# Feed-forward weights loaded by halves, with a second set of sums in the fourth quarter

**Trace summary.** The page is one execution under the profiler, slowest core; times in us unless marked ns, Lnnn a source line. Parts: engine busy times, 40 slices in busy tenths (PEclk is TensorE's granted clock), DMA queues, the critical chain, the costliest instruction groups (busy, mean ns, idle before and its releaser), DMA issues.

```text
span 2803.9 us, 34346 instructions
## 1 busy us (share of the span) xinstructions
PE 2789.1 (99%) x13154; PEld 2329.8 (83%) x13154; DVE 2219.1 (79%) x2554; ACT 1485.1 (53%) x1747; POOL 14.5 (1%) x20
## 2 busy tenths in 40 slices
PE   9999999999999999999999999999999999999998
PEld 8888888888898888888888888888888888888887
DVE  6869757865565888889888877687799888889885
ACT  5544545554544555555455555755655555555564
POOL 0000000000000000000000000000000000000000
PEclk9999999999999999999999999999999999999999
DMA  7546355555545555655655558543665656565654
GB/s 250 202 155 199 112 182 190 186 189 180 165 150 197 196 193 197 206 199 199 202 196 194 196 165 270 177 160 125 204 200 189 203 187 208 197 204 198 204 187 158
DMA packets 276010, 530.71 MB, mean 189 GB/s; under 512 B 8769, under 2 KB 32465, under 8 KB 275393
## 3 DMA queue, kind: packets, MB, share of 16 engines
q1 hardware_dynamic: 274864, 527.01, 56.6%
q0 software_dynamic: 752, 2.04, 0.2%
q10 hardware_dynamic: 288, 0.20, 0.0%
HBM read 527.12 MB, written 2.10 MB: 189 GB/s over the span
## 4 chain that ended last, share of the span: by engine, by line
PE 97%; DVE 1%; DMA 0%; ACT 0%; issue 0%; SPq 0%; DVEq 0%; ACTq 0%
PE ps L817 19%; PE ps L818 19%; PE ps L820 17%; PE ps L1373 10%; PE ps L1375 9%; PE ps L1374 9%; PE ps L826 2%; PE ps L902 1%; PE ps L901 1%; PE ps L900 1%; PE ps L845 1%; PE ps L846 1%; PE ps L850 1%; PE ps L1081 1%; PE ps L1367 1%; PE ps L1061 1%
## 5 line engine op out<-in xcount | busy, mean ns | idle before, releaser
L2450 DVE TENSOR_TENSOR w_lo<-raw,w_hi 128x2048 fp32r<-128x2048 f32 (+4 forms) x301 | 663.0, 2206 | 193.9 <-ACT w_hi L1683 193.1
L1683 ACT ACTIVATE w_hi<-raw 128x2048 fp32r<-128x2048 f32 (+4 forms) x301 | 555.1, 1849 | 259.5 <-DMA raw<-in_ff_w_down 107.4
L817 PE MATMUL ps<-w_hi,x_hi 128*128 128x512 f32 (+4 forms) x1760 | 679.1, 386 | 1.7 <-ACT z L1716 0.7
L818 PE MATMUL ps<-w_lo,x_hi 128*128 128x512 f32 (+4 forms) x1760 | 669.5, 380 | 0.0
L820 PE MATMUL ps<-w_hi,x_lo 128*128 128x512 f32 (+4 forms) x1536 | 582.7, 379 | 0.0
L817 PEld LDWEIGHTS ps<-w_hi,x_hi 128*128 128x128 f32 x1760 | 330.7, 188 | 62.6 <-issue 2.3
L818 PEld LDWEIGHTS ps<-w_lo,x_hi 128*128 128x128 f32 x1760 | 330.9, 188 | 58.6
L820 PEld LDWEIGHTS ps<-w_hi,x_lo 128*128 128x128 f32 x1536 | 288.4, 188 | 53.3
L2217 ACT ACTIVATE w_hi<-raw 128x1024 fp32r<-128x1024 f32 x156 | 164.9, 1061 | 278.4 <-DMA raw<-in_ff_w_up 144.7
L1373 PE MATMUL ps<-w_hi,x_hi 128*128 128x512 f32 x780 | 305.4, 392 | 0.1
L1375 PE MATMUL ps<-w_hi,x_lo 128*128 128x512 f32 x780 | 303.8, 389 | 0.0
(11 more groups left out here) (486 smaller groups left out, 4019.4 us busy)
## 6 DMA issues: line engine op xcount, KB each, us to landing
raw<-in_w_in SPq DMA_DIRECT2D x139, 1024.0 KB, 5.1
raw<-in_ff_w_gate SPq DMA_DIRECT2D x88, 1024.0 KB, 5.2
raw<-in_ff_w_up SPq DMA_DIRECT2D x88, 1024.0 KB, 5.3
raw<-in_ff_w_down SPq DMA_DIRECT2D x88, 1024.0 KB, 5.1
raw<-in_w_out SPq DMA_DIRECT2D x45, 1024.0 KB, 5.2
raw<-in_w_ple_gate SPq DMA_DIRECT2D x16, 1024.0 KB, 5.0
raw<-in_w_in SPq DMA_DIRECT2D x8, 696.0 KB, 4.3
raw<-in_w_in SPq DMA_DIRECT2D x8, 520.0 KB, 3.8
```

What stands on the lines that cost most here:

```text
L817: nc.tensor.matmul(o, x[0][:, k0 + c, s], hi[:, c, 0:width], start=first and c == 0, stop=False)
L818: nc.tensor.matmul(o, x[0][:, k0 + c, s], lo[:, c, 0:width], start=False, stop=False)
L1683: nc.scalar.activation(landed_part(w_hi, u, j), landed_part(raw, u, j), ACT.Copy).then_inc(hi_ready, 1)
L2450: V.tensor_tensor(landed_part(w_lo, u, j), landed_part(raw, u, j), landed_part(w_hi, u, j).bitcast(F32), ALU.subtract).then_inc(parts_read ...
```

**Old kernel.**

| what | value |
|---|---|
| median of 3 runs | 2804.95 us (2803.5 to 2806.48) |
| span of the profiled execution | 2803.9 us |
| mean granted TensorE clock | 0.999 |
| TensorE busy | 2789.1 us, 99% |
| VectorE busy | 2219.1 us, 79% |
| ScalarE busy | 1485.1 us, 53% |
| chain that ended last | TensorE 97%, VectorE 1% |

**Task.**

```python
D_FF = 5632
def swiglu(x, w_gate, w_up, w_down):
    return (jax.nn.silu(x @ w_gate) * (x @ w_up)) @ w_down
...
        u = rmsnorm_2(h, ff1_pre_g[i])
        h = h + 0.5 * rmsnorm_2(swiglu(u, ff1_w_gate[i], ff1_w_up[i], ff1_w_down[i]), ff1_post_g[i])
...
        u = rmsnorm_2(h, ff2_pre_g[i])
        h = h + 0.5 * rmsnorm_2(swiglu(u, ff2_w_gate[i], ff2_w_up[i], ff2_w_down[i]), ff2_post_g[i])
```

**Patch.** Gate, up and down units from the second block on are requested in two halves of 512 KB, and a first half is requested as soon as TensorE has used the first half of the unit that lay there. The order of requests in every quarter is gate's first half, up's first half, gate's second half, up's second half. In blocks 1 to 9 (counted from 0) the last two chunks of the fourth quarter have a set of sums as well; the weight sums have two places in turn. The sums of x for that set are made once in each feed-forward, during the first block (`half_x_sums`). ScalarE, VectorE and TensorE go through the quarters in a new order, and the down results lie in other banks. The core of the diff:

```diff
+    DOUBLE = 3
+    GROUPS = [(p, 0) for p in SUMMED] + [(DOUBLE, 1)]
+    NG = len(GROUPS)
...
+                def load_half(u, j, h, src):
+                    if h:
+                        sp.wait_ge(parts_used, u - (RAW - 1))
+                    else:
+                        sp.wait_ge(firsts_used, first_halves_used(no, u0, u - RAW))
+                    sp.dma_start(slot(j, UC, BW)[:, 2 * h:2 * h + 2],
+                                 src.rearrange("(k p) n -> p k n", p=P)).then_inc((first_landed, raw_landed)[h][j], 16)
+                def gate_and_up_halves(u, i):
+                    for j in range(4):
+                        by_half = ((0, 0), (1, 0), (0, 1), (1, 1))
+                        for m, h in by_half:
...
-            return 6 - 2 * j
+            return (6, 4, 6, 4)[j]
...
+                    if release and c == n // 2 - 1:
+                        m.then_inc(firsts_used, 1)
...
+                def summed_block(u, i):
...
+                    def gate_first(p):
+                        pe.wait_ge(parts_ready, u + (2 * p + 1))
+                        product_of(6, x(p, 0, 0), weights(p, 0, 0))
+                        product_of(2, x(p, 1, 0), weights(p, 0, 1)).then_inc(firsts_used, 1)
...
+                    def gate_second(p):
+                        pe.wait_ge(plain_ready, (s + p) * 2 + 1)
+                        product_of(6, x(p, 2, 0), weights(p, 0, 2))
+                        product_of(2, x(p, 3, 0), weights(p, 0, 3)).then_inc(parts_used, 1)
...
+                    gate_first(0)
+                    turn_hidden(i, 0)
+                    plain(0, 0)
+                    pe.wait_ge(added, i * 4 + a0)
+                    sums(0)
+                    pe.wait_ge(st_done, i * 2 + (turned_before[hname] + 2))
+                    up_first(0)
+                    plain(0, 1)
...
+                    sums(3)
+                    gate_second(3)
+                    gate_first(3)
+                    sums(3, 1)
+                    ups_of_both(3)
...
                 def block_of_hidden(i, last=None):
                     u = i * 12 + (u0 + 8)
                     pe.wait_ge(ff_silu, i + (h0 + 1))
                     pe.wait_ge(added, i * 4 + (a0 - 1))
+                    summed_block(u, i)
                     down(u + 8, i, last)
...
+                first_block_of_hidden()
+                pe.wait_ge(half_xs_ready, no + 1)
                 with pe.Fori(0, FB - 3) as i:
                     block_of_hidden(i + 1)
...
                 def whole_block(i):
...
                     down_added(u + 8, i, 0)
+                    splits(u + 10, 2, 2)
+                    gate_second_lo(0, i + 1)
+                    hidden_product(i)
+                    if isinstance(i, int):
+                        half_x_sums()
+                    first_sum(u + 12, 0, i + 1)
                     down_added(u + 8, i, 1)
-                    pair_plain_lo(0, n)
+                    second_sums(0, i + 1)
+                    third_sum(0, i + 1)
+                    gate_first_lo(u + 12, 0, i + 1)
                     down_added(u + 8, i, 2)
-                    pair_sums(0, n)
-                    sums_lo(n)
+                    sums_lo(0, i + 1)
                     down_added(u + 8, i, 3)
-                    pair_lo(u + 12, 0, n)
-                    hidden_lo(i + 1)
+                    up_first_lo(u + 12, 0, i + 1)
+                    up_second_lo(0, i + 1)
+                    if isinstance(i, int):
+                        half_x_sums_lo()
+                    hidden_lo(i + 1, bank=0)
```

More of the change, by code:

```diff
@@ L397, in build @@
         plain_hi_ready, plain_ready = sem("plain_halves_hi"), sem("plain_halves_ready")
+        first_landed = [sem(f"first_half_landed_{j}") for j in range(RAW)]
+        firsts_used = sem("first_halves_used")
+        half_xs_made, half_xs_hi_ready, half_xs_ready = (
+            sem(n) for n in ("half_x_sums_made", "half_x_sums_hi", "half_x_sums_ready"))
         ws_made, ws_hi_ready, ws_ready, ws_used = (
@@ L667, in load_run, with load_ff @@
                 each(sp, count, body)
-            def load_ff(b, gate, up, down, then):
+            def load_ff(b, no, gate, up, down, row):
                 u0 = first_unit[b]
@@ L688, in down4, with down4_halves @@
                              down[bass.ds(i * BW, BW), j * BW:(j + 1) * BW].rearrange("(k p) n -> p k n", p=P))
-                gate_up(u0, 0)
[L691 to L694, removed]
+                def load_half(u, j, h, src):
[9 more added lines that the diff above has]
+                        for m, h in by_half:
+                            k = j * BW + h * BW // 2
+                            load_half(u + (2 * j + m), (2 * j + m) % RAW, h,
+                                      (gate, up)[m][k:k + BW // 2, bass.ds(i * BW, BW)])
+                def down4_halves(u, i):
+                    for j in range(4):
+                        for h in range(2):
+                            load_half(u + j, j, h, down[bass.ds(i * BW + h * BW // 2, BW // 2), j * BW:(j + 1) * BW])
+                gate_up(u0, 0)
+                gate_and_up(u0 + 8, 1)
+                down4(u0 + 16, 0)
+                with sp.Fori(0, FB - 2) as i:
+                    gate_and_up_halves(i * 12 + (u0 + 20), i + 2)
+                    down4_halves(i * 12 + (u0 + 28), i + 1)
+                sp.wait_ge(ws_used, sums_before(no, 0) + NG_ALL)
+                load_gain(row)
                 down4(u0 + 12 * FB - 4, FB - 1)
@@ L795, in _, with unit @@
             at = [0]
-            def unit(u, j, k0, n, width, bank, first, last, x=(x_hi, x_lo), half=None, low=None, mid=None):
+            def unit(u, j, k0, n, width, bank, first, last, x=(x_hi, x_lo), half=None, low=None, mid=None, release=False):
                 hi = w_hi[:, j, :].rearrange("p (k n) -> p k n", k=UC)
@@ L1388, in plain @@
                             for tt in range(NT):
-                                m = three(bank + tt, x(c, tt), of(w, c), p == 0 and c == 2,
-                                          bank == 0 and p == 3 and c == 3)
-                        return m
-                    first, last = p == pairs[0], p == pairs[-1]
-                    pe.wait_ge(plain_ready, n * 2 + 1)
+                                m = three(bank + tt, x(c, tt), of(w, c), False, bank == 0 and p == 3 and c == 3)
+                        return m
+                    first, last = p == SUMMED_FIRST[0], p == SUMMED_FIRST[-1]
+                    pe.wait_ge(plain_ready, s * 2 + 1)
                     plain(2, gate)
-                    if between:
-                        between()
                     if p < 3:
-                        pe.wait_ge(plain_ready, n * 2 + 2)
+                        pe.wait_ge(plain_ready, s * 2 + 2)
                         plain(0, up)
-                    if first and pairs is SUMMED_FIRST:
+                    if first:
                         pe.wait_ge(xs_ready, (xs_before(no) + 1) * len(xs_runs))
@@ L1418, in summed_pair, with product_of, weights, x @@
                     if p == 3:
-                        pe.wait_ge(plain_ready, n * 2 + 2)
+                        pe.wait_ge(plain_ready, s * 2 + 2)
                         m = plain(0, up)
                     m.then_inc(parts_used, 1)
+                def summed_block(u, i):
+                    n, s = sums_before(no, i), plains_before(no, i)
+                    done = {}
+                    products = {0: 2 * 3 + NG, 1: 2 * 3, 2: 2 * 3 + NG, 3: 2 * 3 + NG, 4: NG, 5: NG, 6: NG, 7: NG}
+                    def product_of(bank, held, moving):
+                        k = done.get(bank, 0)
+                        done[bank] = k + 1
+                        return three(bank, held, moving, k == 0, k + 1 == products[bank])
+                    def weights(p, m, c):
+                        j = 2 * p % RAW + m
+                        return [w[:, j, c * BW:(c + 1) * BW] for w in (w_hi, w_lo)]
+                    def x(p, c, tt):
+                        return [t[:, p * UC + c, tt * P:(tt + 1) * P] for t in (x_hi, x_lo)]
+                    def xsum(p, h, m):
+                        return [half_xs_hi[:, m], half_xs_lo[:, m]] if h else [xs_hi[p][:, m], xs_lo[:, p, m]]
+                    def sum_of(p, h, m):
+                        place = sums_place(i, p, h)
+                        return [ff_ws_hi[place][:, m], ff_ws_lo[place][:, m]]
+                    def gate_first(p):
+                        pe.wait_ge(parts_ready, u + (2 * p + 1))
+                        product_of(6, x(p, 0, 0), weights(p, 0, 0))
+                        product_of(2, x(p, 1, 0), weights(p, 0, 1)).then_inc(firsts_used, 1)
+                    def up_first(p):
+                        pe.wait_ge(parts_ready, u + (2 * p + 2))
+                        product_of(7, xsum(p, 0, 2), weights(p, 1, 0))
+                        product_of(0, xsum(p, 0, 3), weights(p, 1, 1)).then_inc(firsts_used, 1)
+                    def plain(p, m):
```

(233 more changed lines are left out.)

247 lines of the change are left out of this document (148 added, 99 removed).

**Forecast.** TensorE, busy 200 of 200 us, was taken as the bound. Block-edge stalls outweighing the saving (11 us lost) plus entry waits of 7 to 9 us per feed-forward, partly hidden, gave about +22 us: 2825 us, range 2796 to 2845.

**Outcome.** Change in run time: +2.7%.

The kernel with the change took 2879.51 us (2877.95 to 2881.49, 4 runs) beside 2804.61 us before: a ratio of 1.0266, 95% interval 1.0254 to 1.0279. It is 75 us slower. The direction had been forecast; the size, +20 us, and the range up to 2845 us had not been enough.

A forecast was written before the change was run, and what follows sets the result against it.

The forecast's parts named there:

- TensorE bounds the kernel, and the second set saves 12 us there: Feed-forward, fourth quarter: TensorE busy 200 of 200 us; three matmuls, 0.68 us, fewer in each of 18 blocks, 12 us.
- VectorE's extra 4.5 us a block leave it little room: Feed-forward blocks: four more sums and three low parts on VectorE cut its slack from about 22 to 8 in 200 us.
- The dependent stretch: At a block's edge: queue 0.35 us, landing 5.2, ScalarE's copy 1.1, VectorE steps 8.3; together 15.0 us.
- TensorE meets that stretch at bank 6: At each block's opening: TensorE needs bank 6 after 13.6 us, stalls about 1.4 us where 0.68 is saved; 11 us lost.
- eight VectorE steps: At a block's edge: gate's second low part, hidden product, sums, two down additions, gate's first low part; 8.3 us.
- The block after the first waits 7 to 9 us for the half sums of x: Each feed-forward's entry: about 2.5 us of sums and 6 us of VectorE work up to their low part.
- The price of a stall is its length: All TensorE stalls: unstated assumption that each costs only its duration; no extra time was added.

**Why the prediction was right in direction and wrong in size.**

The main cause of the 75 us: in each of 18 blocks TensorE waited 2.4 to 5.3 us, 51.8 us in all, before the fourth down unit, for the addition that frees PSUM bank 4. Two waits for the half sums of x add 9.1 us, matmuls at a lower clock behind these waits some 27 us, and the saved products take off 12.3 us. The change lets the fourth down unit reuse the second unit's bank, has VectorE do the second unit's addition only after the low part of gate's second half, and requests this half behind up's first half. Moving that addition ahead brought the time from 2879.5 to 2824.7 us; requesting gate's second half earlier, with VectorE's order untouched, brought it to 2810.6 us. Taking out the second set, VectorE's extra work, left the waits at 51.6 us. A bank of its own for the fourth unit was not tried.

- *TensorE bounds the kernel, and the second set saves 12 us there.* Right. With gate's second half requested earlier and the wait for the half sums out of the way, the kernel took 2796.8 us with the second set and 2808.6 us without it: 11.8 us. So the change without its waits is a gain of 7.8 us over the kernel before (2804.5 us).
- *VectorE's extra 4.5 us a block leave it little room.* About right as a number (VectorE is busy 2295.4 us with the set and 2224.4 us without it, 3.9 us for each of 18 blocks), without effect here: with 192.7 of 200 us busy on VectorE, TensorE ran 200 of 200 us.
- *The dependent stretch begins when the second down unit is half done: request, landing, copy, VectorE steps.* Right, and its first pieces were well sized. From the request of up's first half at 1226.56 to ScalarE's copy it took 5.14 us (0.62 to the request of gate's second half, 4.50 for its 512 KB, 0.02 more) against 5.2 foreseen, the copy 1.07 against 1.1.
- *TensorE meets that stretch at bank 6, at the block's edge, 60 matmuls later: 1.4 us a block.* This step failed: in the kernel with the change no wait for bank 6 of 0.4 us or more shows, and the 51.8 us are at bank 4. The stretch was followed to its end, eight VectorE steps, and the earlier step in it that TensorE needs was passed over. The addition of the second down unit is the fourth of the eight, and TensorE needs it after 36 matmuls, 8.2 us, because the fourth down unit reuses bank 4. In the block looked at it took 1237.21 - 1226.56 = 10.65 us from the request to the restart, so the stall is 2.5 us. A wait for bank 6 did come up once bank 4 no longer hid it, but a smaller one: up to 0.5 us a block with the addition moved ahead. The addition takes 1.1 us out of the stretch there, which would leave 0.3 of the 1.4 us (an estimate). That run took 2824.7 us, the forecast's 2825, but that is luck: its parts are others, 18.4 us of wait for the half sums, 4.5 us for bank 6 and matmuls at half clock behind the long waits, less the saved products.
- *The block after the first waits 7 to 9 us for the half sums of x.* About right: 4.6 us of wait for them in each feed-forward, and 2.8 us more than usual in the wait for bank 4 just before (5.3 instead of 2.5 us), as the ten additions lie ahead of it on VectorE. Moving TensorE's wait to the product that uses the sums, with the addition ahead, took 15 us off. This part alone turned the change into a small loss, as the forecast's direction needs: with gate's second half requested earlier the steady blocks ran without a wait, the wait for the half sums stayed, and the kernel took 2810.6 us beside 2805.3 us before.
- *The price of a stall is its length.* Not said outright, but the sum was built that way, and it left out some 27 us. Behind 13 of the 20 waits of over 1 us the granted clock fell to a half for a few microseconds. Over the 8 us behind each wait, what the clock lacked to full speed sums to 25.3 us, nearly the 27 by which the matmuls took longer. The kernel's matmuls start 0.23 us apart at full clock; after the wait of 4.57 us for the half sums the second and third start 0.43 us apart. The timeline of the kernel after:

```profile
1039.11 0.79 PE L1425 MATMUL ps<-w_hi,x_hi 128*128 128x512 f32 x1 [4.57 <-DVE half_xs_lo L3484]
1039.70 0.63 PE L1426 MATMUL ps<-w_lo,x_hi 128*128 128x512 f32 x1
1040.13 0.63 PE L1427 MATMUL ps<-w_hi,x_lo 128*128 128x512 f32 x1
```

The Trainium skill's page "TensorE: Matmul & The Clock Gate", in its Part 1 on the clock gate, names two states, 2.4 and 1.2 GHz, which follow how busy the engine has been, and gives 426.7 ns between matmuls of 512 columns in the slow one. This trace agrees with its 0.43 us. In the runs with gate's second half requested earlier and the wait for the half sums out of the way the mean clock is 0.998 to 0.999 again, against 0.989 to 0.990 with the change.

**What to carry to other kernels.**

Follow a new dependent stretch through every instruction in it and ask of each whether the bounding engine needs it, rather than of the last alone: VectorE here went through its instructions in order, and waiting 3.33 us for a landing it held back an addition whose inputs had long been there. When results change banks, list for each reuse who frees the bank and what stands ahead of that instruction in its engine's order. And on a kernel whose TensorE is always busy, count a stall of a few microseconds at more than its length, because the clock may fall behind it: here some 27 us beside 61 us of new idle time.

**What the runs showed of the hardware.**

The fall of the clock after a stall was not regular. Of the 20 waits of over 1 us in the feed-forwards of the changed kernel, 13 were followed by a stretch at half clock (1.2 of 2.4 GHz): all five of 3.0 us or more, and 8 of the 15 of 2.4 to 2.8 us. Two of these with nearly the same length, 2.52 us before 1237.21 and 2.42 us before 1302.72, in windows of 2 us after each (each line has the window, its length, the busy time of TensorE, of its weight loads, of VectorE, ScalarE and GpSimd, then the granted clock, the DMA share and GB/s):

```profile
1237.21:1239.21 2.00, 2.00 (x9) 1.66 (x10) 1.97 (x4) 1.35 (x2) 0.00 (x0) 1.00 0.00 0
1239.21:1241.21 2.00, 2.00 (x11) 1.65 (x10) 2.00 (x3) 2.00 (x3) 0.00 (x0) 1.00 0.00 0
1302.72:1304.72 2.00, 2.00 (x7) 1.65 (x8) 1.97 (x4) 1.35 (x2) 0.00 (x0) 0.80 0.00 0
1304.72:1306.72 2.00, 2.00 (x6) 1.51 (x6) 2.00 (x3) 2.00 (x3) 0.00 (x0) 0.50 0.00 0
```

The first was followed by full clock, the second by half clock. Length alone did not decide in the other runs either: with the addition moved ahead and the wait for the half sums moved late, a wait of 3.20 us before 1030.12 was followed by full clock; with gate's second half requested earlier and that wait moved late, one of 1.80 us before 1023.32 was followed by half clock. With the second set taken out of the change, where the waits are as long (51.6 us in 18), 18 of the 20 were followed by half clock, and a window of 200 us in its steady blocks shows 0.97 where the change has 0.99. Over the 8 us behind each wait the clock lacked 31.8 us there, 6.5 us more than the 25.3 with both sets. That is the likely reason why that run rose by 19 us instead of the 12.3 of the products; what decides whether the clock falls is not shown.
